# Sample attention: the first pair's pooled past scored in slots 1 and 2, short branches in later slots, state loads behind slot 1

### Which function is being tuned?

```python
o_c, p_c = compressed_branch(q, q_pos, full[:, :, 0], full[:, :, 1], cmp_pos_w, slopes)
idx = select_blocks(p_c, q_pos, L)
o_s = selected_branch(q, q_pos, idx, full[:, :, 2], full[:, :, 3], slopes)
o_w = window_attend(q[:, None], q_pos[None], buf[:, None, :, 0], buf[:, None, :, 1], k_pos[None], slopes)[:, 0]
o_nsa = g[:, :, 0] * o_c + g[:, :, 1] * o_s + g[:, :, 2] * o_w
o_g, s_new = gla_recurrence(gq, gk, gv, log_a, gla_s0)
x = x + jnp.concatenate([o_nsa, o_g], axis=-1) @ w_out
x = x + (jax.nn.silu(h2 @ w_gate) * (h2 @ w_up)) @ w_down
```

### Which lines change?

The first pair's pooled keys are turned in slot 1 and scored in slot 2 instead of ahead of all slots. In every pair the normalization of the pooled probabilities moves from slot 0 to 2, the block sum (`imp`) and the turn of the pooled probabilities from slot 1 to 4, the block selection from 2 to 5, the transposes of the window's keys from 0 to 6, the window's scores from 2 to 8, their exponential from 3 to 9, their turn from 9 to 11 and the taking of the short branches from 11 to 13; the next window is loaded in slot 13. The mask of the selected branch is done in two halves, in slots 0 and 1, with a maximum more, and its exponential in slot 2 instead of 1. ScalarE's issue of the state loads and of the rows that go out moves from ahead of the slots to behind slot 1 of the first pair, and GpSimd clears its buffers after the distance tables instead of before.

```diff
         SLOTS = 2 * GROUPS
         assert len(GLA) <= SLOTS
-        SLC_SLOTS = [4, 5, 6, 7, 8, 10, 11, 12, 13]
+        SLC_SLOTS = [4, 5, 6, 7, 8, 9, 10, 12, 13]
         assert len(SLC_SLOTS) == SLC_TURNS
...
             return divmod(n - 1, GROUPS) if slot % 2 == 0 and 1 <= n <= PAIRS * GROUPS else None
 
+        def past_of(pair, slot):
+
+            if pair == 0 and slot in (1, 2):
+                return [("kc_T", 0)] if slot == 1 else [("past", 0)]
+            if pair + 1 < PAIRS and slot >= SLOTS - 2:
+                return [("kc_T", pair + 1)] if slot == SLOTS - 2 else [("past", pair + 1)]
+            return []
+
         def probs_turned(pair, slot):
 
             turned = []
-            if pair < PAIRS and slot == 1:
+            if pair < PAIRS and slot == 4:
                 turned += [("cmp_T", pair)]
-            if pair < PAIRS and slot == 9:
+            if pair < PAIRS and slot == 11:
                 turned += [("win_T", pair, 0), ("win_T", pair, 1)]
             if pair and slot in SLC_SLOTS:
                 turned += [("slc_T", pair - 1, SLC_SLOTS.index(slot))]
             return turned
 
-        order = [("q_T",), ("new_k_T",), ("kc_T", 0), ("cmp", 0), ("new", 0)]
+        order = [("q_T",), ("new_k_T",)]
         places = {}
...
                 if scored(pair, slot):
                     order += [("page_scores", *scored(pair, slot))]
-                if pair < PAIRS and slot == 0:
+                if pair < PAIRS and slot == 4:
+                    order += [("imp", pair)]
+                if pair < PAIRS and slot == 6:
                     order += [("win_k", pair, 0), ("win_k", pair, 1)]
-                if pair < PAIRS and slot == 1:
-                    order += [("imp", pair)]
-                if pair < PAIRS and slot == 2:
+                if pair < PAIRS and slot == 8:
                     order += [("win", pair, 0), ("win", pair, 1)]
                 order += probs_turned(pair, slot)
                 for key in probs_turned(pair, slot):
                     places[key] = len(places)
-                if pair + 1 < PAIRS and slot == SLOTS - 2:
-                    order += [("kc_T", pair + 1)]
-                if pair + 1 < PAIRS and slot == SLOTS - 1:
-                    order += [("cmp", pair + 1), ("new", pair + 1)]
+                for key in past_of(pair, slot):
+                    order += [("kc_T", key[1])] if key[0] == "kc_T" else [("cmp", key[1]), ("new", key[1])]
                 if pair == 0 and slot < len(GLA):
...
         def _(pool):
             nc.gpsimd.memset(q_T[:, :, :, :, :], 0.0).then_inc(cleared, 1)
-            nc.gpsimd.memset(state, 0.0).then_inc(state_cleared, 1)
-            nc.gpsimd.memset(q_pair_T, 0.0)
-            nc.gpsimd.memset(q_own_T, 0.0)
-            nc.gpsimd.memset(att_T, 0.0).then_inc(cleared, 1)
             for table, pattern, base in ((group_dist, [[QUADRANT_PAGES * P, PAGE_GROUP], [1, P]], -PAST_LEN),
...
                 tables_ready, 1)
 
+            nc.gpsimd.memset(state, 0.0).then_inc(state_cleared, 1)
+            nc.gpsimd.memset(q_pair_T, 0.0)
+            nc.gpsimd.memset(q_own_T, 0.0)
+            nc.gpsimd.memset(att_T, 0.0).then_inc(cleared, 1)
             pool.wait_ge(own_landed, 16)
...
 
             def early(pair, slot):
-                if slot == 0:
+                if slot == 6:
                     pe.wait_ge(win_landed, 32 * (pair + 1))
...
                                                        win_kv[:, b, j, 0:P], identity[:, :])
                         last.then_inc(ring.is_filled("win_k", pair, b), 1)
-                elif slot == 1:
+                elif slot == 4:
                     pe.wait_ge(cmp_normed, pair + 1)
                     ring.wait_free(pe, "imp", pair)
                     nc.tensor.matmul(ring.bank("imp", pair)[:, 0:P], consts[:, GROUP_SUM:GROUP_SUM + P], cmp[:, :],
                                      start=True, stop=True).then_inc(ring.is_filled("imp", pair), 1)
-                elif slot == 2:
+                elif slot == 8:
                     for b in range(2):
...
                     last.then_inc(ring.is_filled("state", b), 1)
 
-            transpose_kc(0)
-            past_scores(0)
             for pair in range(PAIRS + 1):
...
                     for key in probs_turned(pair, slot - 1):
                         branch_values(key)
-                    if pair + 1 < PAIRS and slot == SLOTS - 2:
-                        transpose_kc(pair + 1)
-                    if pair + 1 < PAIRS and slot == SLOTS - 1:
-                        past_scores(pair + 1)
+                    for key in past_of(pair, slot):
+                        if key[0] == "kc_T":
+                            transpose_kc(key[1])
+                        else:
+                            past_scores(key[1])
                     if pair == 0 and slot < len(GLA):
...
 
 
-            act.wait_ge(state_cleared, 1)
-            for h in range(GLA_HEADS):
...
+            def load_states():
+
+                act.wait_ge(state_cleared, 1)
+                for h in range(GLA_HEADS):
+                    rows = slice(h % 2 * DK, (h % 2 + 1) * DK)
+                    act.dma_start(state[rows, h // 2, :, h % 2, :],
+                                  a["state_gla"][0, :, h].rearrange("b d e -> d b e")).then_inc(state_landed, 16)
...
+                act.wait_ge(new_rows_out, 16)
...
                                              accum_out=o_mean[:, h:h + 1]).then_inc(o_mean_ready, 1)
 
-            take_kc_T(0)
-            exponentials(0, 0)
             for pair in range(PAIRS + 1):
                 for slot in range(SLOTS):
                     if pair < PAIRS:
                         take_page_T(pair, slot)
-                    if pair < PAIRS and slot == 0:
+                    if pair < PAIRS and slot == 6:
                         take_win_k(pair)
                     for key in probs_turned(pair, slot):
                         if places[key] % 2:
                             take_probs_T(act, nc.scalar, key)
-                    if pair and slot == 1:
+                    if pair and slot == 2:
                         exponentials(pair - 1, 2)
-                    if pair < PAIRS and slot == 3:
+                    if pair < PAIRS and slot == 9:
                         exponentials(pair, 1)
-                    if pair + 1 < PAIRS and slot == 11:
+                    if pair + 1 < PAIRS and slot == 13:
                         load_win(pair + 1)
-                    if pair + 1 < PAIRS and slot == SLOTS - 2:
-                        take_kc_T(pair + 1)
-                    if pair + 1 < PAIRS and slot == SLOTS - 1:
-                        exponentials(pair + 1, 0)
+                    for key in past_of(pair, slot):
+                        if key[0] == "kc_T":
+                            take_kc_T(key[1])
+                        else:
+                            exponentials(key[1], 0)
                     if pair == 0 and slot < len(GLA):
                         gla_step(slot)
+                    if pair == 0 and slot == 1:
+                        load_states()
                 if pair == 0:
...
                 neg_of(1, maxima[:, 1:2])
 
-            def score_selected(pair):
+            def score_selected(pair, half):
 
                 s = slc[pair % 2]
-                ring.wait_evacuated(dve, "page_scores", pair, GROUPS - 1)
-                ring.wait_evacuated(dve, "new", pair)
-                old = s[:, :PAST_LEN].rearrange("p (n k) -> p n k", k=SEL_BLOCK)
-                flags = broadcast(unselected[:, 0:N_SEL - 1].rearrange("p (n a) -> p n a", a=1),
-                                  [P, N_SEL - 1, SEL_BLOCK])
-                biased(old, old, flags, 2)
+                blocks, keys = (N_SEL - 1) // 2, PAST_LEN // 2
+                if half == 0:
+                    ring.wait_evacuated(dve, "page_scores", pair, GROUPS - 1)
+                    ring.wait_evacuated(dve, "new", pair)
+                old = s[:, half * keys:(half + 1) * keys].rearrange("p (n k) -> p n k", k=SEL_BLOCK)
+                flags = broadcast(unselected[:, half * blocks:(half + 1) * blocks].rearrange("p (n a) -> p n a", a=1),
+                                  [P, blocks, SEL_BLOCK])
+                if half == 0:
+                    biased(old, old, flags, 2)
+                    return
+                done(biased(old, old, flags, 4))
                 last = unselected[:, N_SEL - 1:N_SEL].to_broadcast([P, DEC_SEQ])
                 done(biased(s[:, PAST_LEN:], s[:, PAST_LEN:], last, 3))
                 done(nc.vector.tensor_tensor(maxima[:, 2:3], maxima[:, 2:3], maxima[:, 3:4], ALU.max))
+                done(nc.vector.tensor_tensor(maxima[:, 2:3], maxima[:, 2:3], maxima[:, 4:5], ALU.max))
                 neg_of(2, maxima[:, 2:3])
...
 
             dve.wait_ge(tables_ready, 1)
-            score_past(0)
             for pair in range(PAIRS + 1):
                 for slot in range(SLOTS):
```

(27 more changed lines are left out.)

### Where does the old version spend its time?

How to read it: one execution, slowest core, us unless ns; L and a number is a source line. 1 busy time by engine, 2 the same in 40 slices (tenths; PEclk the granted TensorE clock), 3 DMA queues, 4 the chain that set the end, 5 groups by cost and what they waited for, 6 DMA issues and landing times. The chain is left out here.

```text
span 1903.6 us, 32778 instructions
## 1 busy us (share of the span) xinstructions
PE 1769.6 (93%) x12026; PEld 1562.7 (82%) x12026; DVE 968.7 (51%) x1908; ACT 635.8 (33%) x1362; POOL 461.1 (24%) x439
## 2 busy tenths in 40 slices
PE   8999999898999986988598799999999998999998
PEld 6878777787888873555387699999999998999997
DVE  6634226068888862644355444444444445444443
ACT  5424212156666642444311111111111111444443
POOL 3311204012111114333110111111111111544543
PEclk9999999969999996999799899999999998999999
DMA  5368886322322006677533111111111102021120
GB/s 200 108 203 255 238 250 205 133 75 93 109 80 87 3 26 222 209 218 215 162 129 104 54 51 44 44 44 44 44 44 44 44 22 84 31 92 69 54 77 24
DMA packets 194998, 201.53 MB, mean 106 GB/s; under 512 B 18061, under 2 KB 173608, under 8 KB 194760
## 3 DMA queue, kind: packets, MB, share of 16 engines
q1 hardware_dynamic: 183208, 180.38, 30.7%
q10 hardware_dynamic: 8736, 10.55, 1.7%
q0 software_dynamic: 2944, 9.18, 1.5%
HBM read 163.87 MB, written 40.31 MB: 107 GB/s over the span
## 5 line engine op out<-in xcount | busy, mean ns | idle before, releaser
L3042 PE MATMUL up_bank<-normed_lo,gate_up_hi 128*128 128x384 f32 (+1 forms) x1056 | 346.0, 328 | 7.3 <-DVE gate_up_lo L3084 7.3
L3043 PE MATMUL up_bank<-normed_hi,gate_up_hi 128*128 128x384 f32 (+1 forms) x1056 | 345.8, 327 | 0.0
L3044 PE MATMUL up_bank<-normed_hi,gate_up_lo 128*128 128x384 f32 (+1 forms) x1056 | 345.8, 327 | 0.0
L3042 PEld LDWEIGHTS up_bank<-normed_lo,gate_up_hi 128*128 128x128 f32 x1056 | 198.6, 188 | 7.4 <-DVE gate_up_lo L3084 7.4
L3043 PEld LDWEIGHTS up_bank<-normed_hi,gate_up_hi 128*128 128x128 f32 x1056 | 198.6, 188 | 0.0
L3044 PEld LDWEIGHTS up_bank<-normed_hi,gate_up_lo 128*128 128x128 f32 x1056 | 198.6, 188 | 0.0
L3253 DVE TENSOR_TENSOR normed_lo<-hidden,normed_hi 128x1088 fp32r<-128x1088 f32 x89 | 116.5, 1315 | 151.5 <-ACT normed_hi L3187 151.5
L3078 POOL TENSOR_TENSOR gate_up_lo<-gate_up_raw,gate_up_hi 128x2048 fp32r<-128x2048 f32 x20 | 92.1, 4607 | 380.5 <-ACT gate_up_hi L3051 380.5
L3234 PE MATMUL down_bank<-normed_lo,normed_hi 128*128 128x384 f32 x528 | 174.1, 330 | 8.6 <-POOL normed_lo L3219 8.4
L3056 ACT ACTIVATE silu<-up_bank 128x384 f32<-128x384 f32 (+1 forms) x66 | 31.4, 475 | 450.8 <-PE up_bank L3044 450.8
L3219 POOL TENSOR_TENSOR normed_lo<-down_raw,normed_hi 128x256 fp32r<-128x256 f32 x88 | 136.1, 1550 | 184.1 <-ACT normed_hi L3195 184.1
(11 more groups left out here) (363 smaller groups left out, 3180.5 us busy)
## 6 DMA issues: line engine op xcount, KB each, us to landing
cmp_pages<-in_cache_nsa_kv SPq DMA_DIRECT2D x256, 128.0 KB, 2.5
pages<-in_cache_nsa_kv SPq DMA_DIRECT2D x256, 128.0 KB, 2.3
gate_up_raw<-in_w_gate SPq DMA_DIRECT2D x22, 512.0 KB, 3.9
gate_up_raw<-in_w_up SPq DMA_DIRECT2D x22, 512.0 KB, 5.2
down_raw<-in_w_down SPq DMA_DIRECT2D x8, 1408.0 KB, 5.9
w_in_raw<-in_w_in SPq DMA_DIRECT2D x20, 512.0 KB, 4.6
gla_in<-gla_in_rows SPq DMA_DIRECT2D x8, 896.0 KB, 4.7
gla_in_rows<-y SPq DMA_DIRECT2D x24, 256.0 KB, 3.1
```

The lines of the kernel that those rows point to most:

```text
L3042: nc.tensor.matmul(out, w_hi, x_lo, start=(k == 0), stop=False)
L3043: nc.tensor.matmul(out, w_hi, x_hi, start=False, stop=False)
L3044: last = nc.tensor.matmul(out, w_lo, x_hi, start=False, stop=(k == KT - 1))
```

### How long did it take before?

| | |
|---|---|
| median of three runs | 1909.85 us |
| profiled execution | 1905.38 us, span 1903.6 us |
| mean granted TensorE clock | 0.963 of full speed |
| PE busy | 1769.6 us (93%) |
| DVE busy | 968.7 us (51%) |
| ACT busy | 635.8 us (33%) |
| POOL busy | 461.1 us (24%) |
| samples' stage, first to last page score (L2174) | 735.64 to 910.99 us |

### What happened to the run time?

The edit cost 0.73% of the run time.

The changed kernel takes 1923.34 us (median of 8 runs, 1915.86 to 1926.93) where the kernel before takes 1908.49 us (median of 8): ratio 1.0073, 95% interval 1.0056 to 1.0090, that is 0.73% slower. The profiled execution took 1926.36 us and its span is 1924.6 us; it reached the samples' stage 4.6 us later than the profiled run of before (718.96 against 714.38 us), on instructions that are the same in both, so the stages are compared by themselves.

The account below looks back on a forecast made before the run. Two waits were taken to set TensorE's pace: the sample stage's head and the selected exponential opening pairs 1 to 3. Minus 2, plus 8, plus 0.3 gave about 6 us slower: 1916 us, range 1904 to 1923.

Parts of the forecast that it names:

- The loss per pair: Pairs 1 to 3: lost filler, the small pooled product and the half clock cost 2.7 us each, 8 us for three.
- The lost filler: Wait opening pairs 1 to 3: TensorE loses 2.1 us of window transposes and scores, paid later in packed slots.
- the block sum and turn of the pooled probabilities: Pairs 1 to 3: these now follow the late scores; no separate size was given.
- The exponential was said to start when it did before: Selected branch, pairs 1 to 3: start near 831.7 again, the saved normalization about paying for the split mask's extra step.
- taking one page less behind the exponential: Pairs 1 to 3: ScalarE takes one page less after the selected exponential, saving 0.5 us.
- The head's gain: Head of the sample stage: linear-attention exponentials near 737, about 6 us earlier, of which about 2 us are kept.
- the time at which ScalarE reaches its loads: Head of the sample stage: ScalarE's issue block of about 10 us stands behind slot 1, from some 726 to 736.
- filler of the head's wait: First pair: window transposes (1.09 us) and scores (1.03 us) filled this wait and move into slots 6 to 8.
- The last pair: Last pair: its chain grows by 0.3 us.

### Why was the prediction right in direction and too small in size?

The main cause of the slower time is that the window branch left the wait at the head of each pair. Its key transposes and scores ran while TensorE waited for the selected exponential; in later slots, where the matmuls stand back to back, they are paid, and the wait stays. With the window alone put back for pairs 1 to 3 (counted from 0, the first pair being pair 0), all else changed, the kernel took 1909.06 us, 0.9999 of the kernel before; the changed kernel takes 1.0073 of it. The window is not the whole cause. With it alone late in these pairs, and the pooled branch and the mask as before, the kernel took 1.0024 of the kernel before, against 0.9998 with all three as before: about a third of the loss by time, two thirds (8.5 of 12.7 us) in the traces of these pairs. Two turns of the selected branch moved by a slot together with the window; their part was not separated. The rest came only together with the other moves; with the pooled branch alone put back the kernel took 1.0035, with the mask alone in one piece 1.0034.

- **Direction.** The forecast was 6 us slower, 1916 us, with 1904 to 1923 as the range. Measured were 14.9 us between the medians, 1923.34 us, which is 0.3 us above the top of the range. The sum had a gain of 2 us at the head, a loss of 8 us in pairs 1 to 3 and 0.3 us in the last pair; the traces show a loss of 1.5, 12.7 and 1.6 us.
- **The loss per pair, put at 2.7 us, is 4.1 to 4.4 us.** The lost filler (matmuls that had run inside a wait) was named rightly, but priced little above the matmuls themselves (1.09 and 1.03 us). The stretch from a pair's first transposes of selected probabilities to the next pair's first page scores grew by 3.0, 2.9 and 2.5 us. The 1.3 to 1.6 us ahead of it are a later exponential (next point) and the block sum and turn of the pooled probabilities, which the forecast had behind the late scores but hardly priced: from the start of these scores to the first selected transposes it is now 2.71 us in each pair, where it was 1.01, 1.91 and 1.90 us; with the pooled branch put back it was 1.05, 1.91 and 1.91 us. Part of the difference is the clock: TensorE now idles 7.79 us in one piece in the third pair, where it idled 2.83 and 1.97 us, and in the busy 4 us from 2.5 us behind the end of that wait the granted clock is 0.54 of full speed, close to the lower of its two levels (1.2 and 2.4 GHz), where it was 1.00 in the 4 us from 3.0 us behind the end of the wait before. In pairs 1 to 3 the same matmuls are busy for 113.10 us, against 110.67 us with the window back. Putting only the window late cost these pairs 8.5 us in the traces, 4.3 us of it idle and 4.2 us busy, and the kernel 0.26% of its time, about 5 us.
- **The exponential was said to start when it did before; it held in one pair of three.** In pair 1 it starts 7.24 us behind the pair's scores, against 7.11 us. In pairs 2 and 3 it starts 1.04 and 1.25 us later. There the mask's two halves took 5.70 us in the first and 6.15 us in the second of these pairs, against 4.41 and 4.42 us in one piece before. The split alone does not do it: with the mask in one piece again it took 5.70 and 5.61 us. In these cases the mask starts while GpSimd's page copies run; in the kernel before it started as a copy ended, took 4.41 us, and the copies behind it were the slow ones, 5.06 us for two. The late window has a part in this: with the window alone late, two copies ran back to back at that point, the pooled normalization ahead of the mask took 0.89 and 0.80 us instead of 0.34 and 0.29, and the exponential started 0.5 us later in both pairs, the mask taking 4.41 us. The split has a part too: in these two pairs the second half took 2.68 us in every run that split the mask, against 2.29 us in pair 1. One step held well: taking one page less behind the exponential saves 0.5 us (5.01 us from its start to the late scores before, 4.52 us after, in the third pair).
- **The head's gain failed.** The chain's exponentials were forecast 6 us earlier; they came 1.7 us earlier, and the first pair grew from 68.20 to 69.71 us. Six kernels with the same instructions in that pair took 67.6 to 70.3 us, so it gained nothing. The step that failed is the time at which ScalarE reaches its loads: I put it some 12 us into the stage, and it came at 15.7. GpSimd's clearing had been moved to where VectorE starts its first operation, 64 x 512 elements: it took 5.19 us, where it took 0.42 us before, and ScalarE waited 6.31 us for what VectorE makes of it before it came to the loads. With the clearing done by VectorE in its idle time, the operation took 0.62 us, the loads started at 11.7 us, the exponentials 5.2 us earlier (4.0 us of it by the earlier loads), the first pair took 63.92 us, and the kernel with the slots of before 1902.86 us, 0.9972 of the kernel before. So the head's moves with this clearing were worth 4 us in the first pair, more than the 2 us I kept, and the order of clears had taken them back; the kernel before with only its clears moved to VectorE was not run. The forecast also counted the window's 1.09 and 1.03 us as filler of the head's wait. These are rows of the third pair; in the first pair the window's transposes ran behind that wait (it ended at 728.14 us), from 730.50 us, and took 1.92 us. The Trainium skill's page "SBUF — State Buffer", section "Who interferes with whom", says that a VectorE `tensor_scalar` in its two-port form and a GpSimd operation share a port pair, and that the later one is blocked until the earlier instruction ends. The trace agrees on the block: VectorE's operation started 0.09 us behind GpSimd's first clear and ended only behind the fourth, 5.19 us later, so here it stayed blocked over four instructions in a row.
- **The last pair, put at 0.3 us, lost 1.6 us.** Its chain grew by 0.4 us, about as forecast. The rest lies behind the wait, where matmuls ran longer at the lower clock: in this pair they were busy for 17.10 us at a mean granted clock of 0.76, against 16.19 us at 0.81. With the mask still split, this pair took 26.33 us when the window was put back and 27.95 us when the pooled branch was; why the clock came back sooner in one than in the other is open.

### What carries over to other kernels?

Work that stands in a wait was free only there: before moving such work, look at what fills the wait afterwards and how full the slots are that take it, and price it at the clock that TensorE gets behind a longer wait as well as by its matmuls. A clear on GpSimd is best kept away from where VectorE starts an operation, or given to VectorE itself if that idles, as it did here for 13.10 us; and a load block on an engine that the chain needs moves the chain by as much as it is late.

### What did the runs show of the hardware?

One VectorE operation of 0.42 us took 5.19 us in each of the six runs in which GpSimd's clears began just before it, and 0.62 us without them. A VectorE mask with two inputs from SBUF took 5.70 us instead of 4.41 us, whole or in halves, where it started while GpSimd's page copies ran; where it started as a copy ended it took 4.41 us, and two copies of 128 x 512 elements beside it took 5.06 us, one of which takes 0.61 us elsewhere. And the granted clock does not come back with the first matmul behind a wait: it was 0.50 of full speed over the 4 us around the end of the 7.79 us wait and 0.54 over the next 4 us, all of them busy.
